# Twelve token tiles loaded first and normed ahead of the powers; modulation rows no longer behind the identity matrix

### What does this kernel compute?

```python
def _modulate_input(x, cond, w_mod_l, b_mod_l):
    m = jax.nn.silu(cond) @ w_mod_l + b_mod_l
    shift, scale, gate = jnp.split(m[:, None, :], 3, axis=-1)
    h = _ln(x) * (1.0 + scale) + shift
    return h, gate

def _s5_bidir(u, lam_re, lam_im, log_dt, b_re, b_im, c_re, c_im, d_skip, ...):
    ...
    dt = jnp.exp(log_dt[d])[:, None]
    mag = jnp.exp(lr * dt)
    ar = mag * jnp.cos(li * dt)
    ai = mag * jnp.sin(li * dt)
    ...
    bbr = fr[..., None] * br - fi[..., None] * bi
    bbi = fr[..., None] * bi + fi[..., None] * br
    ...
```

### Which lines change?

Each of the twelve tiles gets a buffer of its own (six in X, four in Y, two in H); SyncE issues all twelve right behind the small parameters, then the modulation biases and then the B coefficients. GpSimd's first weight load waits until tile 3 has landed. VectorE and ScalarE both norm the tiles ahead of the tables and powers. PE's modulation rows wait for their weights and the conditioning only, no longer for the two identity and permutation matrices.

```diff
--- before.py
+++ after.py
@@ -148,7 +148,7 @@
         self.xn = X[:, 0:12288].rearrange("p (t n) -> p t n", n=1024)
         self.sm = {n: K1(128) for n in ["dt", "ldr", "ldi", "c", "s", "mag", "e2", "t1", "t2", "t3", "t4", "den", "fr"]}
         self.sm.update({"am1": self.sm["dt"], "fi": self.sm["mag"], "half": self.sm["t4"]})
-        self.xin = [X[:, 12288 + i * 2048:14336 + i * 2048].bitcast(F32) for i in range(4)]
+        self.xin = [t[:, c:c + 2048].bitcast(F32) for t, cs in ((X, range(12288, 24576, 2048)), (Y, range(20480, 28672, 2048)), (H, (1024, 3072))) for c in cs]
         self.uaA = X[:, 0:4096].rearrange("p (g s m) -> p g s m", s=8, m=16)
         self.uaB = X[0:64, 4096:8192].rearrange("p (g s m) -> p g s m", s=8, m=16)
         self.Xs = X[:, 0:26112].bitcast(F32).rearrange("p (r l k g) -> p r l k g", r=2, l=6, k=17)
@@ -723,11 +723,11 @@
                 frees[b] = [("es", ot, half)]
                 frees[b + 1] = [("ds", ot, half)]
 
+    for n in range(4):
+        mod_row(0, n, n)
     q.wait_ge("identb")
     q.wait_ge("ident")
     q.wait_ge("pswb")
-    for n in range(4):
-        mod_row(0, n, n)
     for n in range(4):
         mod_col(0, n, 6 + n % 2)
     ln(0)
@@ -776,7 +776,7 @@
             if tt >= 1:
                 p = tt - 1
                 q.wait_ge("nmr", 0, p)
-                e.activation(out=K.xn[:, p, :], in_=K.xin[p % 4], func=AF.Identity, bias=K.nmr[:, p % 3:p % 3 + 1],
+                e.activation(out=K.xn[:, p, :], in_=K.xin[p], func=AF.Identity, bias=K.nmr[:, p % 3:p % 3 + 1],
                              scale=K.rstd[:, p % 3:p % 3 + 1]).then_inc(*q.up("xn", 0, p))
 
     def ln_out(l):
@@ -1063,9 +1063,9 @@
     e.activation(out=K.sc[:], in_=K.cc[:], func=AF.Silu).then_inc(*q.up("sc"))
     q.wait_ge("LDT")
     e.activation(out=K.sm["dt"], in_=K.LDT, func=AF.Exp).then_inc(*q.up("dt"))
+    ln_in()
     prep_tables()
     prep_powers()
-    ln_in()
     q.wait_ge("bglu")
     ln_out(0)
     first_stage()
@@ -1144,7 +1144,7 @@
                 q.wait_ge("xin", tt)
                 if tt >= 3:
                     q.wait_ge("xn", 0, tt - 3)
-                stats(K.stats, K.mv, K.xin[tt % 4], tt % 3, "mv", 0, tt)
+                stats(K.stats, K.mv, K.xin[tt], tt % 3, "mv", 0, tt)
             if tt >= 1:
                 p = tt - 1
                 q.wait_ge("sd", 0, p)
@@ -1596,10 +1596,10 @@
             if ot % 2 and ot < 13:
                 wpm((ot + 3) // 2)
 
-    prep_small()
+    ln_in()
     q.wait_ge("ident")
     e.tensor_copy(out=K.identb[:], in_=K.identf[:]).then_inc(*q.up("identb"))
-    ln_in()
+    prep_small()
     q.wait_ge("psw")
     e.tensor_copy(out=K.pswb[:], in_=K.pswf).then_inc(*q.up("pswb"))
     q.wait_ge("subg")
@@ -1678,6 +1678,7 @@
         e.dma_start(out=K.V[h % 2][:, 0:2, :], in_=dr["cache_v"][h]).then_inc(*dma.up(f"Vc{h % 2}", "Vc", h))
 
     e.memset(K.mhalf[:], -0.5).then_inc(*q.up("mhalf"))
+    q.wait_ge("xin", 3)
     for n in range(4):
         load(("wmod", 0, n), dr["wmod"][0, n], 8, 512, ("mod", 0, n))
     load(("wq", 0), dr["win_e"][4], 8, 512, ("qk", "q", 3, 2))
@@ -1882,20 +1883,18 @@
     for i, nm in enumerate(("lq1", "lk1", "lq2", "lk2")):
         e.dma_start(out=K.lq[:, i, :], in_=dr[nm].partition_broadcast(128)).then_inc(*dma.up("lq", "lq"))
     e.dma_start(out=K.identf[:], in_=dr["ident"]).then_inc(*dma.up("ident", "ident"))
-    for tt in range(4):
+    for tt in range(12):
         e.dma_start(out=K.xin[tt], in_=dr["xin"][tt * 128:(tt + 1) * 128, :]).then_inc(*dma.up(f"xin{tt}", "xin", tt))
+    for n in range(4):
+        bmod(0, n)
     for nm, t in (("BR", K.B[0]), ("BI", K.B[1])):
         e.dma_start(out=t, in_=dr[{"BR": "b_re", "BI": "b_im"}[nm]]).then_inc(*dma.up(nm, nm))
-    for n in range(4):
-        bmod(0, n)
-    for tt in range(4, 12):
-        q.wait_ge("xn", 0, tt - 4)
-        e.dma_start(out=K.xin[tt % 4], in_=dr["xin"][tt * 128:(tt + 1) * 128, :]).then_inc(*dma.up(f"xin{tt % 4}", "xin", tt))
     for nm, t in (("psw", K.pswf), ("h0", K.h0), ("keep", K.keep), ("subg", K.subg), ("bglu", K.bglu), ("bfno", K.bfno), ("nz", K.nz), ("dcv", K.dcv), ("Dtab", K.Dtab)):
         src = dr[{"psw": "pswap", "Dtab": "ssm_d"}.get(nm, nm)]
         e.dma_start(out=t if nm == "psw" else t[:], in_=src).then_inc(*dma.up(nm, nm))
     for nm, t in (("CR", K.Cc[0]), ("CI", K.Cc[1])):
         e.dma_start(out=t, in_=dr[{"CR": "c_re", "CI": "c_im"}[nm]]).then_inc(*dma.up(nm, nm))
+    q.wait_ge("xn", 0, 9)
     bmod(0, 4)
     bmod(0, 5)
 
```

### What does the profiler show before the change?

The page is one execution under the profiler, slowest core; times in us unless marked ns, Lnnn a source line. Parts: engine busy times, 40 slices in busy tenths (PEclk is TensorE's granted clock), DMA queues, the critical chain, the costliest instruction groups (busy, mean ns, idle before and its releaser), DMA issues.

```text
span 1759.0 us, 25838 instructions; the slowest of 8 cores (1731.2 to 1759.0 us)
## 1 busy us (share of the span) xinstructions
PE 1290.7 (73%) x8380; PEld 714.2 (41%) x8380; DVE 1108.7 (63%) x1965; ACT 793.3 (45%) x1579; POOL 90.2 (5%) x128
## 2 busy tenths in 40 slices
PE   0038999788587965776677776765981999999795
PEld 0025555333243454434444444443430765444342
DVE  0667888799248744365776667764796424554397
ACT  0525434233242356338887788875232532222121
POOL 0000000000021000300011011100000000000000
PEclk9989999898698988888988799887995999999898
DMA  9372435553898235954023122221237310444433
GB/s 143 100 171 52 112 107 127 143 174 111 201 242 181 95 120 167 195 105 88 22 55 60 42 48 54 55 58 49 84 109 166 67 31 26 72 72 72 108 127 124
DMA packets 89603, 181.86 MB, mean 103 GB/s; under 512 B 23032, under 2 KB 51576, under 8 KB 82816
## 3 DMA queue, kind: packets, MB, share of 16 engines
q1 hardware_dynamic: 65872, 120.57, 22.0%
q0 software_dynamic: 23600, 59.64, 21.2%
HBM read 177.57 MB, written 59.10 MB: 135 GB/s over the span
## 4 chain that ended last, share of the span: by engine, by line
PE 42%; DVE 19%; ACT 13%; DMA 11%; issue 10%; SPq 4%; DVEq 0%; ACTq 0%; POOL 0%; POOLq 0%
ACT m_X L968 6%; PE m_ps L703 5%; PE m_ps L479 4%; DVE m_X L1261 4%; ACT m_Y L767 3%; PE m_ps L527 3%; PE m_ps L341 3%; DVE m_stats L1120 3%; PE m_ps L721 2%; PE m_ps L680 2%; PE m_ps L467 2%; PE m_ps L715 2%; DMA m_H<-lk 2%; DMA m_Y<-s_opW 2%; DMA m_X<-xin 2%
## 5 line engine op out<-in xcount | busy, mean ns | idle before, releaser
L767 ACT ACTIVATE m_Y<-m_ps 128x512 bf16<-128x512 f32 (+4 forms) x379 | 210.9, 586 | 152.8 <-PE m_ps L544 38.9
L1419 DVE TENSOR_REDUCE m_nmx<-m_ps 128x1 f32<-128x1280 f32 (+1 forms) x192 | 217.0, 1131 | 62.3 <-PE m_ps L527 44.1
L968 ACT ACTIVATE m_X<-m_ps,m_nmx 128x1280 bf16<-128x1280 f32 (+1 forms) x192 | 199.3, 1038 | 16.2 <-DVE m_rz L1426 12.5
L767 ACT ACTIVATE m_X<-m_ps 128x128 f32<-128x128 f32 (+5 forms) x202 | 82.1, 416 | 191.5 <-PE m_ps L467 48.9
L1261 DVE TENSOR_TENSOR m_X<-m_Y 128x1024 f32<-128x1024 f32 x128 | 151.1, 1222 | 15.7 <-DMA s_opQ<-m_X 9.2
L527 PE MATMUL m_ps<-m_X 128*128 128x512 bf16 (+1 forms) x384 | 110.1, 403 | 62.0 <-ACT m_X L968 59.8
L543 PE MATMUL m_ps<-m_identb,m_X 128*128 128x128 bf16 x704 | 104.5, 231 | 20.4 <-ACT m_junk L987 13.3
L544 PE MATMUL m_ps<-m_dg,m_X 128*128 128x128 bf16 x704 | 104.8, 231 | 0.0
L293 PE MATMUL m_ps<-m_wr,m_sc 128*2 128x512 bf16 x96 | 25.8, 424 | 106.8 <-DVE m_subg L1606 106.8
L341 PE MATMUL m_ps<-m_H,m_wr 128*128 128x512 bf16 x384 | 96.9, 406 | 1.6 <-ACT m_H L787 1.6
L543 PEld LDWEIGHTS m_ps<-m_identb,m_X 128*128 128x128 bf16 x704 | 72.2, 104 | 53.7 <-issue 47.2
(11 more groups left out here) (224 smaller groups left out, 2389.7 us busy)
## 6 DMA issues: line engine op xcount, KB each, us to landing
m_wr<-wmod POOLq DMA_DIRECT2D x12, 1024.0 KB, 17.1
m_wr<-win_e POOLq DMA_DIRECT2D x12, 1024.0 KB, 13.0
m_X<-xin SPq DMA_DIRECT2D x24, 512.0 KB, 4.6
s_opW<-m_Y SPq DMA_DIRECT2D x16, 512.0 KB, 2.7
s_opQ<-m_X SPq DMA_DIRECT2D x32, 256.0 KB, 4.1
m_Y<-s_opW SPq DMA_DIRECT2D x16, 512.0 KB, 5.5
m_Y<-s_opQ SPq DMA_DIRECT2D x16, 512.0 KB
m_wr<-wfno POOLq DMA_DIRECT2D x8, 1024.0 KB, 9.8
```

The lines of the kernel that those rows point to most:

```text
L767: e.activation(out=out, in_=in_, func=AF.Copy, scale=scale).then_inc(*q.up(*label))
L968: e.activation(out=K.Pm[i % 2][m][:, 0:n], in_=K.bank(3 * m, 3)[:, 0:n], func=AF.Exp, bias=K.nmx[:, c:c + 1], scale=1.0, accum_out=K.Z[:, ...
L1419: e.reduce_max(out=K.nmx[:, c:c + 1], in_=K.bank(3 * m, 3)[:, 0:256 if kind else 1280], axis=AX.X, negate=True).then_inc(*q.up("nm", i, m))
```

### How fast was the old version?

| | us |
|---|---|
| median of 3 runs (lowest, highest) | 1762.35 (1758.72, 1764.59) |
| the profiled execution's own time | 1760.63 |
| its span, slowest core | 1759.0 (cores 1731.2 to 1759.0) |
| PE busy | 1290.7 (73%) |
| VectorE busy | 1108.7 (63%) |
| ScalarE busy | 793.3 (45%) |
| VectorE's first operation | 20.86 |
| PE's first matmul | 106.78 |
| PE's first transpose of a normed tile | 130.82 |

### Faster or slower?

The kernel needs nearly the same time, 0.42% less.

The kernel after takes 1752.16 us in the median of 6 runs (1750.74 to 1754.55); the kernel before, run beside it, 1759.12 us (6 runs, 1755.59 to 1764.59). The ratio is 0.9958, with a 95% interval of 0.9940 to 0.9975: 7.0 us or 0.42% faster.

A forecast was written before the change was run, and what follows sets the result against it. Tile 11's landing was taken to bound the start: near 66 us, plus some 7.5 to the powers (73.5), plus 31.2 to the B products (104.7, 3.8 us earlier). Predicted 1758 us, range 1743 to 1771.

The forecast's parts named there:

- The powers can't shrink, and the products come 31.2 us behind their start: Before PE's first transposes: start of the powers to ScalarE's last table copy stays 31.2 us, then the B products start.
- The stretch from tile 11's landing to the powers: VectorE and ScalarE at the start: stats, norm, two table loads and the sines take some 7.5 us, an estimate.
- The two queues take turns by packet: DMA engines at the start: weight and small-load queues alternate packets, 0.86 us a row for small loads beside weights.
- eight pairs at 1.05 us: DMA engines: a tile packet and a weight packet taking turns cost 1.05 us a pair, eight rows for each engine.
- Tile 11 lands near 66 us: Token loads: weights held to about 16.5 us, tiles 0 to 5 come fast, the rest meet 40 weight packets; landing near 66.
- 6.5 tiles: Token loads behind tiles 0 to 5: the other 6.5, 54 packets for each engine, share the engines with the weights.
- Nothing behind the products waits for loads: After the B products: nothing waits for loads, so their 3.8 us earlier start reaches the kernel's end.
- The strongest way to the other side: Token loads: worse bandwidth sharing, or four early-released weight loads ahead of the last tiles; tile 11 near 80 us, kernel 1771.
- The modulation rows lie off the path: PE's early modulation rows: off the path to the B products, as VectorE takes them up only after the first operator block.

### Why was the prediction right on direction and range, and short on size?

The forecast was 1758 us, a gain of 4.4 us by an earlier landing of the last token tile; the measured gain is 7.0 us.

**The main cause, and that it is shown.** The change is faster because GpSimd's weight loads now wait until the fourth token tile has landed, and so the small vectors and the tiles no longer take turns with them from the start. With that wait alone added to the kernel before, the kernel takes 0.9833 of its time and the B products start at 81.5 us instead of 109.7; with the whole change but for that wait it takes 1.0191 and they start at 133.3. The whole change reaches 0.9958 and 99.4 us: its other parts together give back some 18 us of what the wait brings, counted at the products.

**Where they give it back.** The powers and their copies, 31.4 us from first to last, need only vectors that land by 14 us. Norming first puts them behind the last tile, which lands at 59.8 us. Undoing that order alone gains little, as a second wait stands behind it: modulation rows that run early free four weight buffers early, four more weight loads enter the DMA engines, and the last small parameter that VectorE waits for lands at 97.2 us. With the powers first the products gain 2.6 us, with the rows back 1.6 (within what cores differ by), with both 28.3 (99.4 to 71.1), and the kernel takes 0.9789 of the time before. Neither part alone would have shown what the other costs. What is then left of the change beside the wait, a buffer for each tile and the order of the transfers, is worth 10.4 us at the products (81.5 to 71.1), though the times of the two kernels are not told apart (0.9833 and 0.9789 of the time before, with intervals that overlap).

**The powers can't shrink, and the products come 31.2 us behind their start.** Right: 31.5 us on the profiled core. The stretch from tile 11's landing to the powers, forecast at 7.5 us, took 8.3 on that core.

**The two queues take turns by packet.** The arithmetic held. Before the change two loads of 128 rows landed 6.9 us apart beside the weights; after it tiles 8 to 11 landed 7.6, 8.0 and 7.9 us apart, forecast at 8.4 (eight pairs at 1.05 us). The rate agrees: a pair of 8 KB and 4 KB rows on 16 engines at the 200 GB/s of that stretch is 0.98 us. The Trainium skill, in "DMA: Bandwidth & Descriptors" (Queues, rings and completion order), states that each engine goes round-robin between the queues with work, a packet at a time; the landings 7.6 to 8.0 us apart agree. They don't tell whether a turn is one row or a transfer's share on an engine (eight rows here): both give the same landings.

**Tile 11 lands near 66 us.** This is the term that was mis-sized: it landed at 59.8 on the profiled core and between 53 and 60.4 on the eight. Two things were off, in opposite directions. The weights were let in at 21.4 us and not at 16.5, as little moved at first: 32 GB/s between 5 and 10 us, with the DMA engines busy for 0.16 of that time. And by the time the weights moved, more tiles were through: up to tile 7, VectorE found each one there when it was free, so that four tiles and not six and a half were seen to pay for turns. The forecast let the weights in 2 us behind the fourth tile; but the window from 20 to 25 us still moved at 343 GB/s, no less than tiles alone (338 from 15 to 20 us), though the weights were issued from 21.4 us on. The sum had a slip as well: behind tiles 0 to 5 six tiles are left and not 6.5, and 6.5 tiles are 52 packets for each engine and not 54.

So the place of the products was missed by more than the time: they were forecast at 104.7 us and started at 99.6. The median core gained 10.4 us there and the slowest core's time 7.0; why the slowest core gains less than the median one is not shown, and that the time came out nearer to the forecast than the place did is luck.

**Nothing behind the products waits for loads.** Right: the first projection starts 33 us behind the products in both kernels, and the gain of the median core is the same at its start and at the last stage.

**The strongest way to the other side,** that loads released by the early rows get ahead of the last tiles, did not happen to the tiles. When tile 11 landed at 59.8 us, the weight queue was still at its first five loads: the fourth landed at 58.7, and the rope tables behind the fifth at 68.7 and 71.1. It did happen to the small parameters behind the tiles. There it cost nothing in this order, by a margin of 2.4 us (0.4 to 3.8 on the eight cores). The forecast had no term for these parameters, so that they did not end the wait was luck.

**The modulation rows lie off the path.** Right for PE, whose results VectorE takes up only at 114 us. It missed that their other effect, the release of weight buffers, which delays the small parameters, lies 2.4 us from it.

### What carries over to other kernels?

At the start of a kernel ask of each transfer not how large it is but which queue it shares the engines with: a 32 KB vector with five others still ahead of it took 38 us beside 1 MB weight loads that nobody needed for another 60 us, and one wait on the weight queue took that away. Then start the longest chain of computation whose inputs land first, and let loading run under it, rather than put it behind the loads. And an operation moved ahead of its need also frees its buffers ahead of need; look at which loads that starts, and at what small transfers stand behind them.

### What did the runs show of the hardware?

A transfer's bytes said little of its time beside the weights. keep, subg, bglu and bfno, 128 rows of 4 to 64 bytes each, kept SyncE's queue busy for 9.65, 7.47, 6.79 and 6.83 us apiece, about as long as a 512 KB tile took to land; in the kernel before, issued at 99.8 to 101.3 us with no weight load under way, each took 0.43 us. Whether the weights or the twelve tiles ahead of them in the queue hold the issue, no run here tells apart. That SyncE is held at the issue itself was not expected; it shows in the timeline of the kernel after:

```profile
20.82 9.65 SPq L1894 DMA_DIRECT2D m_keep<-keep  x1
...
30.51 7.47 SPq L1894 DMA_DIRECT2D m_subg<-subg  x1
```

The same 16 engines moved the weights, alone on them, at 155 GB/s (120 to 132 us of the kernel before), and tiles and coefficients, alone on them, at 338 and 344. All cores read the same weights and each its own tokens; no run here tells whether that is the reason, or the queue, or the row size.

In the kernel after, TensorE's granted clock on core 2 fell to its lower level (1.2 GHz) at about 41.5 us, 3.5 us after the first of the four early modulation rows had ended. It moved between the two levels until 65 us and then stayed at the lower one, though PE was idle from 62 to 115 us, until the transposes:

```profile
45.00:50.00 5.00, 0.67 (x2) 0.00 (x0) 0.59 (x4) 1.44 (x2) 0.53 (x1) 0.50 1.05 192
55.00:60.00 5.00, 1.30 (x4) 0.44 (x5) 0.24 (x1) 0.13 (x1) 0.42 (x1) 0.81 1.02 209
65.00:70.00 5.00, 0.00 (x0) 0.00 (x0) 1.78 (x11) 2.92 (x7) 0.00 (x0) 0.50 1.09 192
...
80.00:100.00 20.00, 0.00 (x0) 0.00 (x0) 11.63 (x34) 15.89 (x12) 0.00 (x0) 0.50 0.88 174
```

In the kernel before, where PE was idle to 106.8 us, the rows of core 5 show 1.00 until 116 us, 0.98 until 120 and 0.50 behind that. What the clock lacks on core 2 up to 120 us adds up to 36 us of full clock, or 36 / 1749 = 0.021 of the mean; the median of the eight cores fell from 0.907 to 0.887, and with the rows back behind the matrices it is 0.904. It cost next to nothing: both kernels begin their transposes at 0.50, where 8 of them take about 1.0 us against 0.61 later, for two such groups before and four after, which makes some 0.7 us. A mean granted clock over the span compares kernels only where PE works in the same stretches.
